# Four-layer sequence model: the adaLN modulation product moved from GpSimd and VectorE to TensorE, in column strips

**Profiler page.** How to read it: one execution, slowest core, us unless ns; L and a number is a source line. 1 busy time by engine, 2 the same in 40 slices (tenths; PEclk the granted TensorE clock), 3 DMA queues, 4 the chain that set the end, 5 groups by cost and what they waited for, 6 DMA issues and landing times.

```text
span 1832.4 us, 25121 instructions
## 1 busy us (share of the span) xinstructions
PE 1484.3 (81%) x10736; PEld 1381.8 (75%) x10736; DVE 1140.4 (62%) x1155; ACT 614.1 (34%) x883; POOL 695.6 (38%) x522
## 2 busy tenths in 40 slices
PE   2595467999959768667799976979997889979996
PEld 1595456999959435667799964979996877779996
DVE  7666875788866795689926535555555442355554
ACT  0342023333323323323314411444443442344442
POOL 7595802999968860999913000000000000000000
PEclk9897678999979755879969998999998985899999
DMA  6464113666736421223316500435553340135551
GB/s 211 174 251 170 69 65 133 217 241 242 253 115 244 169 69 48 93 69 125 129 69 194 185 8 1 145 113 186 186 187 107 138 138 1 41 115 186 188 185 70
DMA packets 42289, 253.31 MB, mean 138 GB/s; under 512 B 4865, under 2 KB 5249, under 8 KB 17985
## 3 DMA queue, kind: packets, MB, share of 16 engines
q1 hardware_dynamic: 40752, 245.39, 38.5%
q10 hardware_dynamic: 864, 4.47, 0.6%
q0 software_dynamic: 560, 1.84, 0.4%
HBM read 248.79 MB, written 1.05 MB: 136 GB/s over the span
## 4 chain that ended last, share of the span: by engine, by line
PE 60%; DVE 21%; POOL 12%; ACT 2%; DMA 2%; issue 2%; SPq 0%; POOLq 0%; DVEq 0%; ACTq 0%
PE PS L337 30%; PE PS L473 13%; POOL ada_stage L278 6%; DVE w_lo L319 5%; POOL ada_stage L274 4%; PE PS L335 3%; PE PS L442 2%; POOL ada_acc L282 2%; DVE x_scaled L418 2%; DMA ada_stage<-in_ada 2%; DVE act_lo L431 1%; DVE arena L861 1%; PE PS L1391 1%; PE PS L1033 1%; PE PS L1133 1%
## 5 line engine op out<-in xcount | busy, mean ns | idle before, releaser
L319 DVE TENSOR_TENSOR w_lo<-w_stage,w_hi 128x1024 fp32r<-128x1024 f32 x372 | 587.1, 1619 | 136.7 <-ACT w_hi L312 136.1
L337 PE MATMUL PS<-act_hi,w_hi 128*128 128x256 f32 x1792 | 530.4, 296 | 88.9 <-DVE w_lo L319 28.4
L337 PE MATMUL PS<-act_lo,w_hi 128*128 128x256 f32 x1792 | 524.3, 293 | 0.0
L337 PE MATMUL PS<-act_hi,w_lo 128*128 128x256 f32 x1792 | 523.8, 292 | 0.0
L337 PEld LDWEIGHTS PS<-act_hi,w_hi 128*128 128x128 f32 x1792 | 361.8, 202 | 95.9 <-DVE act_lo L431 20.8
L312 ACT ACTIVATE w_hi<-w_stage 128x1024 fp32r<-128x1024 f32 x372 | 371.3, 1047 | 93.5 <-DMA w_stage<-in_w 52.2
L337 PEld LDWEIGHTS PS<-act_lo,w_hi 128*128 128x128 f32 x1792 | 362.0, 202 | 0.0
L337 PEld LDWEIGHTS PS<-act_hi,w_lo 128*128 128x128 f32 x1792 | 361.1, 202 | 0.0
L473 PE MATMUL PS<-mlp_hi,w_hi 128*128 128x256 f32 x1024 | 288.2, 281 | 7.7 <-DVE mlp_lo L525 4.7
L473 PE MATMUL PS<-mlp_lo,w_hi 128*128 128x256 f32 x1024 | 286.9, 280 | 0.0
L473 PE MATMUL PS<-mlp_hi,w_lo 128*128 128x256 f32 x1024 | 286.8, 280 | 0.0
(11 more groups left out here) (277 smaller groups left out, 1774.4 us busy)
## 6 DMA issues: line engine op xcount, KB each, us to landing
w_stage<-in_w SPq DMA_DIRECT2D x186, 1024.0 KB, 4.9
ada_stage<-in_ada SPq DMA_DIRECT2D x96, 512.0 KB, 5.7
arena<-in_ssm_in ACTq DMA_DIRECT2D x1, 2048.0 KB, 8.1
x_res<-in_x ACTq DMA_DIRECT2D x1, 1024.0 KB, 6.9
out<-x_scaled ACTq DMA_DIRECT2D x1, 1024.0 KB, 3.9
x_scaled<-ada_stage POOLq DMA_DIRECT2D x1, 448.0 KB, 4.8
ada_stage<-ada_stage POOLq DMA_DIRECT2D x1, 384.0 KB, 5.8
x_scaled<-ada_stage POOLq DMA_DIRECT2D x1, 320.0 KB, 5.0
```

The lines of the kernel that those rows point to most:

```text
L319: vec.tensor_tensor(wlo[s][:, c], stage[s][:, c], whi[s][:, c].bitcast(F32), ALU.subtract).then_inc(*w_lo.mark(q, h))
L337: m = pe.matmul(o, w[:, k, c], a[:, k, :], start=first, stop=last)
```

**Timings so far.**

| what | us |
|---|---|
| median of the timed runs (3) | 1827.31 (1818.72 to 1833.34) |
| the profiled execution's own time | 1833.83 |
| span of the profile | 1832.4 |
| TensorE / its weight loads / VectorE / ScalarE / GpSimd busy | 1484.3 / 1381.8 / 1140.4 / 614.1 / 695.6 |
| granted TensorE clock, mean | 0.871 |

**Task.**

```
c_act = silu(c)
for layer in 0, 1:
    mod = c_act @ ada_w[layer] + ada_b[layer]          # (1, 1024) @ (1024, 6144)
    shift1, scale1, gate1, shift2, scale2, gate2 = split(mod, 6)
    h = rms_norm(x, norm_mix[layer]) * (1 + scale1) + shift1
    y = conv+HGRN2 mixer(h)  if layer == 0  else  stick-breaking attention(h)
    x = x + gate1 * y
    h = rms_norm(x, norm_mlp[layer]) * (1 + scale2) + shift2
    x = x + gate2 * (relu(h @ w1)**2 @ w2)             # 1024 -> 4096 -> 1024
```

**Patch.**

- **The product.** A group is four units (512 columns of `mod`). Its weights are loaded as two halves of 1 MB (blocks 0 to 3 and 4 to 7 of all four units; 2 KB runs). For each half TensorE makes 4 x 4 matmuls: stationary is `c_padded[:, block, :]`, 128 x 32 with `c_act` in column 0 and zeros in the rest, moving are the 128 columns of one unit's block, and unit a of the four goes to column strip 32a of the array and to partitions 32a to 32a+31 of one PSUM bank. ScalarE copies the 128 x 128 result to `ada_rows`; one matmul against columns 0, 32, 64 and 96 of the identity turns its four rows into four columns of bank 6. GpSimd and VectorE have no part in it any more.
- **Slots and order of the loads.** Groups 0 to 3 go to the arena (eight slots, none waited for), with weight 0 after group 1 and weight 1 after group 3. Later halves go round three slots, two in `ada_stage` and one that is `x_scaled`; half n waits until TensorE has read half n-3, and one in `x_scaled` also for the low parts of norm 0, 1 or 2. SP issues groups 4 to 11 after weight 15, groups 12 to 17 after weights 21, 25, ... 41, groups 18 to 23 after weights 50, 52, ... 60.
- **Order on TensorE.** Groups 0 to 3 after the sums of norm 0; one group before each of the eight levels of HGRN; in MLP 0 a group after every odd chunk and its columns after the next; in layer 1's projections a group after every even tile and its columns after the next; none in stick-breaking.
- **Norm 0** is made ahead of the modulation: x * rstd first, then gain and shift in one pass (ScalarE for the high part, VectorE again in full for the low part).
- **Waits by pair.** The first `pe_up` after a norm waits for each pair of low parts as it comes to it. The zero matmuls of `pe_mlp` are gone; the first down product starts the sums with its flag. `pe_gates` waits for the normed tiles only.

```diff
+        def ada_slot(g, kh):
+            if g < START_GROUPS:
+                n = 2 * g + kh
+                return arena[:, 2048 * (n + 1):2048 * (n + 2)], ada_here[3 + n], 1
+            n = 2 * (g - START_GROUPS) + kh
+            t = xa_flat if n % 3 == 2 else adaf[:, (n % 3) * 2048:(n % 3 + 1) * 2048]
+            return t, ada_here[n % 3], n // 3 + 1
+
+        def sync_group(g):
+            for kh in range(2):
+                t, here, _ = ada_slot(g, kh)
+                n = 2 * (g - START_GROUPS) + kh
+                if g >= START_GROUPS:
+                    if n >= 3:
+                        sp.wait_ge(*ada_read.at(n - 3))
+                    if n % 3 == 2:
+                        sp.wait_ge(*vec_norm.at(ADA_BEHIND[g], "lo", KT - 2))
+                src = p["ada"][4 * g:4 * g + 4, :, kh * 512:(kh + 1) * 512].rearrange("a p n -> p a n")
+                sp.dma_start(t.rearrange("p (a n) -> p a n", a=4), src).then_inc(here, 16)
+
+        def pe_group(g, row_bank=7):
+            if g >= START_GROUPS + 1:
+                pe.wait_ge(*ada_row.at(g - 1))
+            for kh in range(2):
+                t, here, n = ada_slot(g, kh)
+                t = t.rearrange("p (a k n) -> p a k n", a=4, k=4)
+                pe.wait_ge(here, 16 * n)
+                for k in range(4):
+                    for a in range(4):
+                        m = pe.matmul(PS[32 * a:32 * a + 32, row_bank * 512:row_bank * 512 + P],
+                                      cpad[:, 4 * kh + k, :], t[:, a, k, :], start=kh == 0 and k == 0,
+                                      stop=kh == 1 and k == 3, skip_group_check=True, tile_position=(0, 32 * a))
+                m.then_inc(*ada_read.mark(2 * (g - START_GROUPS) + kh))
+
+        def act_rows(g, row_bank=7):
+            act.wait_ge(*ada_read.at(2 * (g - START_GROUPS) + 1))
+            if g >= 4:
+                act.wait_ge(*ada_col.at(g - 4))
+            act.activation(ada_rows[:, g % 4, :], bank(row_bank, P), ACT.Copy).then_inc(*ada_row.mark(g))
+
+        def pe_columns(g):
+            pe.wait_ge(*ada_row.at(g))
+            pe.matmul(PS[:, 6 * 512 + 4 * g:6 * 512 + 4 * g + 4], ada_rows[:, g % 4, :], ident[:, 0:97:32],
+                      start=True, stop=True, skip_group_check=True).then_inc(*ada_col.mark(g))
...
-        def pe_up(q, o_of, token_major=False):
+        def pe_up(q, o_of, token_major=False, norm=None):
...
+                    if t == 0 and k % 2 == 0 and norm is not None:
+                        pe.wait_ge(*vec_norm.at(norm, "lo", k))
...
-            pe.wait_ge(*vec_norm.at(MLP_NORM[l], "lo", KT - 2))
-            for b in range(4):
-                for t in range(2):
-                    pe.matmul(PS[:, b * 512 + t * S:b * 512 + (t + 1) * S], zr[:, 0:P], zr[:],
-                              start=t == 0, stop=False, skip_group_check=True)
+            pe.wait_ge(*vec_norm.at(MLP_NORM[l], "scaled", KT - 1))
...
+                if groups is not None and 1 <= c <= 12:
+                    if c % 2:
+                        pe_group(groups + (c - 1) // 2)
+                    else:
+                        pe_columns(groups + (c - 1) // 2)
...
             for lev in range(7):
-                if lev in columns:
-                    pe_columns(*columns[lev])
+                pe_group(groups + lev)
+                if lev:
+                    pe_columns(groups + lev - 1)
...
+            pe_group(groups + 7)
+            pe_columns(groups + 6)
+            pe_columns(groups + 7)
...
+            groups = {Q_OUT0 + 1: list(range(4, 12))}
+            groups |= {Q_MLP0 + 3 + 4 * n: [12 + n] for n in range(6)}
+            groups |= {Q_QK + 2 * n: [18 + n] for n in range(6)}
+            for g in range(START_GROUPS):
+                sync_group(g)
+                if g % 2:
+                    sync_weights(g // 2)
+            for q in range(2, TOTAL):
+                sync_weights(q)
+                for g in groups.get(q, ()):
+                    sync_group(g)
...
             pe.wait_ge(*consts.at())
             pe_norm_program(0)
-            pe_normed(0)
-            pe_gemm(Q_IN, 12, act_out, units=START_UNITS)
+            pe.wait_ge(*vec_mod.at("c"))
+            for g in range(START_GROUPS):
+                pe_group(g, 2 + g)
+                if g:
+                    pe_columns(g - 1)
+            pe_columns(START_GROUPS - 1)
+            pe_gemm(Q_IN, 12, act_out, norm=0)
```

More of the change, by code:

```diff
@@ L22 @@
 UNITS = 6 * D // P
-START_UNITS = 2 * KT
+START_GROUPS = 4
 MLP_CHUNKS = FF // CW
@@ L255, in vec_start_units @@
[L255 to L287, removed]
-                else:
-                    pe.wait_ge(*ada_sum.at(a))
-                pe.matmul(PS[:, col_bank * 512 + a:col_bank * 512 + a + 1], adacc[:, a % 4, :], ones_f[:, 0:1],
-                          start=True, stop=True, skip_group_check=True).then_inc(*ada_col.mark(a))
-        def vec_mod_add(a0, a1, col_bank=6):
-            vec.wait_ge(*ada_col.at(a1 - 1))
-            vec.tensor_tensor(mod[:, a0:a1], bank(col_bank)[:, a0:a1], par["ada_b"][:, a0:a1],
+        xa_flat = xa[:].rearrange("p k t -> p (k t)")
@@ L338, in pe_up, with pe_gemm @@
             m.then_inc(*w_used.mark(q))
-        def pe_gemm(q0, n, evacuated, token_major=False, units=None):
+        def pe_gemm(q0, n, evacuated, token_major=False, groups=None, norm=None):
             for i in range(n):
@@ L358, in act_copies @@
                                scale=scale).then_inc(*act_out.mark(q))
+                if groups is not None and i % 2 == 0:
+                    act_rows(groups + i // 2)
         def vec_residual(q0, n, gate):
@@ L508, in act_mlp_program @@
                 act_prep(q + 2)
+                if groups is not None and c % 2 and c <= 11:
+                    act_rows(groups + (c - 1) // 2)
                 if between is not None and c == 7:
@@ L611, in act_hgrn @@
             act.activation(hg_ex, hg_ex, ACT.Exp).then_inc(*act_mix.mark("hgrn exp"))
+            for g in range(groups, groups + 8):
+                act_rows(g)
             act.wait_ge(*pe_mix.at("hgrn out"))
@@ L1501, in sync_program @@
-            for a in range(START_UNITS):
-                unit(a)
-            sp.wait_ge(*start_sum.at(START_UNITS - 1))
-            for q in range(TOTAL):
-                if q >= 2:
-                    sp.wait_ge(*w_lo.at(q - 2, 1))
-                sp.dma_start(stage[q % 2][:], p["w"][q:q + 1, :, :].rearrange("a p n -> (a p) n")).then_inc(
-                    w_here[q % 2], 16)
-                for a in units.get(q, ()):
-                    unit(a)
+            groups = {Q_OUT0 + 1: list(range(4, 12))}
```

175 lines of the change are left out of this document (93 added, 82 removed).

**Forecast.** The chain was taken as 60% TensorE, 21% VectorE, 12% GpSimd, the question being where TensorE has room for GpSimd's modulation product. Nine terms summed to about -45 us: 1789 on the profiled scale, 1782 as median, range 1748 to 1815.

**Effect.** Run time went down by 4.3%.

| | before | after |
|---|---|---|
| median of the runs (range, number) | 1830.32 us (1818.72 to 1834.53, 4) | 1749.76 us (1743.10 to 1752.90, 4) |
| profiled execution (span) | 1833.83 (1832.4) | 1743.10 (1741.7) |

The ratio is 0.9565, interval 0.9510 to 0.9619: faster by 80.6 us, where 45 were forecast. The time lies inside the range and near its lower end.

A forecast was written before the change was run, and what follows sets the result against it.

The forecast's parts named there:

- rival A: Strips working abreast on TensorE: a group takes 2.5 us instead of 4.3, so the kernel takes 1760 us; chance 0.20.
- term 1: Start: transfers without waits among them bring the first projection matmul from 71.24 to 40 us, -31 us.
- Term 2: Input projections: no columns of 12 units any more, -2 us.
- term 4: Norms 1 and 2 without GpSimd beside them, together -5 us.
- term 5: Products behind norms start after the first pair of low parts and without zero matmuls, together -18.3 us.
- the price of a group: Modulation on TensorE: 64 instructions at 58.4 ns plus 0.6 us make 4.3 us a group, 4.5 with its columns.
- term 7: Layer 1's projections: 27 us for six groups, -2 columns, 3 transfers, 2 stall at the second projection; together +30.
- term 3: HGRN: -8.5 us up to the keys, then +1 for TensorE's sum and +4.5 for transfers; together -3.
- Rival B: Every change of strip exposes the weight load, 3.5 us more a group, so the kernel takes 1852 us; chance 0.10.
- the rule on row groups: Weight loads overlap running matmuls only when the row group differs: 10.8 us a group, kernel near 1910 us.
- term 8: Stick-breaking: heads without GpSimd's units beside them and the normings -7 us, ScalarE's wait -2; together -9.
- term 9: MLP 1 keeps its 145 us of GpSimd, whose SSM constants come no earlier relative to it: 0 us.

The follow-up runs named there:

- runs 10 and 11: GpSimd's wide operations of the SSM constants held until norm 3's last low part: 1741.91 us in the kernel after, 1818.72 us in the kernel before.
- run 1: Kernel after with a group's two inner loops exchanged, so each strip gets its four products before the next strip begins: 1776.35 us.
- edits 1, 3 and 6: Kernel after with, separately: strip loops exchanged, 1776.35 us; first product awaiting the last pair of low parts, 1760.27; layer 1's groups one projection step later, 1749.84.
- early halves: Kernel after with group 4's loads issued behind weight 11 and group 5's first half behind weight 12, instead of behind weight 15: 1726.55 us, one run.
- run 12: Kernel after with filler matmuls around norm sums, GpSimd held until norm 3's last low part, early halves, and weight 51 ahead of group 18: 1719.78 us.

**Why the prediction was right, and where its terms were off.**

The range held, but the mechanism at its centre didn't: 1749.76 lies nearer to rival A's 1760 than to 1782. It lies inside by 2 us, since the range was drawn to below A, and in the profiles 9.5 us of the gain are the alignment of two engines in norm 3 (runs 10 and 11), which is luck and which no term had.

**The start** (term 1) came as worked out: 38.84 for 40, and its transfers at 328 GB/s. Term 2 held within 2 us; of term 4, norm 2 within 0.1 and norm 1, with its share of term 5, within 3.

**The failed step is the price of a group,** "4.3, the row of the same shape". That row had strips that are kept for eight instructions; the change alternates them. Its 29.5 ns an instruction are under the 40 that the prediction itself named as a sign of being wrong. Rival A had this and stopped at 2.5 us; it is 1.9, and with the loss of the product behind it and the columns 2.3 instead of 4.5. In MLP 0 that is 6 x -2.2 = -13 where -11.5 were missed; the first product (+1.0, 8.35 us) and the down products (+1.1) give some back. In layer 1's projections it is -13 of -16.5, and the 3 us added for transfers were not needed either (both in term 7). The stall of 2 us at the second projection was right: TensorE pauses 3.8 us there, and group 18 fills 1.9 of them. In HGRN (term 3) TensorE's 55.2 us became 40.3 of work and 11.7 of waits for the three slots, 52.0 in all: the transfers were the next bound, as rival A said. Rival B falls with run 1: with a change of strip after each matmul a group takes 1.9 us, with the strips kept 4.3. So falls the rule on row groups that stood beside it (the Trainium skill, "TensorE: Matmul & The Clock Gate", Part 3, The mechanism): with one row group for all four strips the estimate by it was 10.8 us a group, and the trace has 1.9. The Trainium skill ("TensorEngine Tiling (Array Packing)", Theoretical Speedup) gives up to 4x for a dimension of 32; here four strips in turn are 2.25 times as fast as kept ones (4.26 over 1.89).

**Starts of the products** (term 5): -18.3 in all was too much. Where nothing else disturbs, MLP 2 shows the parts: pairs -1.05 instead of -1.9, the zero matmuls -1.0 instead of -0.8, the down products +1.1. Norm 6 to MLP 3 shows +3.4 instead of -6.8; there 5.6 is the clock in the forgetting attention (115.0 us for 109.4, last section), which no part of the change touches.

**Stick-breaking** (term 8): -14.9 for -9. Heads came at 3.88 from the third on, as said. Missed is the stretch from the end of the last norming to the end of the first head: it lasted 16.2 us beside GpSimd's units (651.25 to 667.47) and 9.3 without (585.98 to 595.32); that they are its cause was not tried.

**MLP 1** (term 9, "0", and its share of term 5): GpSimd's operations do not come earlier relative to the MLP, as said. But norm 3 stood in the rows with 17.4 us of low parts beside them, and I did not ask how near they were to missing each other. VectorE begins them 35.2 us behind stick-breaking in after, 37.2 before; GpSimd's first wide product comes at 38.0 and 36.7. In edits 1, 3 and 6 it comes at 36.8 to 37.1, and their low parts take 17.5 us.

**Norm 4 and the SSM** (no term, "0") took 2.6 us more; 1.2 of it is norm 4's sums (6.3 us for 5.1), the rest was not followed up.

**What to carry to other kernels.**

When a small product goes into strips, read the row's order of strips before its rate: four strips in turn ran 2.25 times as fast as strip by strip, by an exchange of two loops. A wait made finer ahead of a product on an idle TensorE gives back much of what it wins; filling the idle time with matmuls that nobody reads won 2.1 to 3.4 us at each of four norms out of six, where the finer wait gave 1.05 and the removed zero matmuls 1.0. A faster engine can set off a transfer that makes the next weight late, so read the stretch behind it too. And where an engine beside the path runs wide operations, see whether it meets the short serial part of a norm: one wait for it was worth 15 us in the kernel before.

**What was not expected of the hardware.**

From the first product of the four query projections to the output projection (the forgetting attention between them; the same instructions in every version) the profiles took 115.0 us in seven kernels, 109.4 or 109.5 in three (before among them), and 98.0, 103.9, 117.7 and 122.9 in one each. TensorE is busy nearly throughout; what differs is where its granted clock returns from 0.50 (1.2 GHz) to full. After, and then early halves, windows that start 49 us behind the first query product:

```profile
1434.50:1459.50 25.00, 25.00 (x78) 17.57 (x78) 6.10 (x24) 6.23 (x25) 0.00 (x0) 0.50 0.00 0
1459.50:1500.45 40.95, 39.64 (x155) 27.88 (x154) 12.17 (x45) 13.60 (x48) 0.00 (x0) 0.68 0.00 1
```
```profile
1435.00:1460.00 25.00, 25.00 (x106) 17.86 (x106) 8.04 (x31) 8.77 (x33) 0.00 (x0) 0.73 0.00 0
1460.00:1484.02 24.02, 22.71 (x127) 16.27 (x127) 10.29 (x38) 10.81 (x38) 0.00 (x0) 1.00 0.00 1
```

It explains in these profiles up to 25 us between executions, and probably the two short ones of run 12 (1702.54 and 1703.88 beside 1718.53 to 1724.20), which have no profile. Why the clock returns there in some executions stays open, as does the slower down product.
